# A decoder trunk kernel: the order of transposes and first projection products at a layer's start, and the place of the fetch of their weights

**Trace summary.** The page is one execution under the profiler, slowest core; times in us unless marked ns, Lnnn a source line. Parts: engine busy times, 40 slices in busy tenths (PEclk is TensorE's granted clock), DMA queues, the critical chain, the costliest instruction groups (busy, mean ns, idle before and its releaser), DMA issues.

```text
span 2557.8 us, 29586 instructions
## 1 busy us (share of the span) xinstructions
PE 2312.9 (90%) x10142; PEld 1285.4 (50%) x10142; DVE 1205.5 (47%) x2666; ACT 896.1 (35%) x1842; POOL 176.9 (7%) x355
## 2 busy tenths in 40 slices
PE   5999989788999999999589998997989999899993
PEld 3476434555665554444246654445656655444442
DVE  4435288876663341111333445788766623311115
ACT  2122278864552111111222313797645511111113
POOL 0000032000000000000200000410000000000002
PEclk9999999899999989999799999998999999899996
DMA  6110001220100059999710001014010010799995
GB/s 255 28 52 27 33 14 43 80 63 1 50 1 28 33 216 371 422 423 422 297 43 30 33 27 37 14 52 129 2 50 1 1 36 33 302 408 422 422 414 214
DMA packets 101106, 353.79 MB, mean 138 GB/s; under 512 B 20246, under 2 KB 39660, under 8 KB 76396
## 3 DMA queue, kind: packets, MB, share of 16 engines
q1 hardware_dynamic: 89456, 310.15, 31.2%
q0 software_dynamic: 11520, 41.95, 4.3%
HBM read 296.03 MB, written 55.91 MB: 138 GB/s over the span
## 4 chain that ended last, share of the span: by engine, by line
PE 62%; DVE 13%; issue 8%; DMA 8%; ACT 6%; POOL 1%; SPq 1%; PEldq 1%; PEld 1%; DVEq 0%; ACTq 0%; POOLq 0%
PE bank L802 10%; PE bank L1259 9%; PE bank L1152 9%; DMA w_ring<-in_expert_w_up 7%; PE bank L882 6%; PE bank L791 6%; PE bank L805 5%; PE bank L1280 4%; PE bank L914 4%; ACT group_arena L1540 3%; DVE group_arena L2006 2%; DVE residual L2385 1%; PE bank L1169 1%; PE bank L1214 1%; DVE group_arena L1781 1%
## 5 line engine op out<-in xcount | busy, mean ns | idle before, releaser
L802 PE MATMUL bank<-w_ring,normed_cols 128*128 128x260 f32 (+4 forms) x1280 | 436.9, 494 | 10.7 <-ACT heads_cols L1565 8.9
L802 PEld LDWEIGHTS bank<-w_ring,normed_cols 128*128 128x128 f32 x1280 | 239.4, 193 | 180.1 <-issue 153.4
L805 PE MATMUL bank<-normed_cols,w_ring 128*128 128x512 f32 x640 | 281.1, 599 | 7.1 <-ACT group_arena L1442 6.2
L791 PE MATMUL bank<-ident,group_arena 128*128 128x128 f32 (+1 forms) x1200 | 183.4, 295 | 113.6 <-DVE group_arena L1781 91.2
L1259 PE MATMUL bank<-w_ring,group_arena 128*128 128x512 f32 x512 | 227.5, 597 | 7.5 <-DMA w_ring<-in_expert_w_up 4.0
L1152 PE MATMUL bank<-w_ring,heads_cols 128*128 128x512 f32 x512 | 225.5, 595 | 2.0 <-DVEq L261 2.0
L791 PEld LDWEIGHTS bank<-ident,group_arena 128*128 128x128 f32 (+1 forms) x1200 | 146.7, 150 | 158.3 <-issue 80.4
L805 PEld LDWEIGHTS bank<-normed_cols,w_ring 128*128 128x128 f32 x640 | 122.0, 193 | 158.7 <-issue 150.8
L882 PE MATMUL bank<-group_arena 96*128 96x512 f32 (+7 forms) x384 | 155.8, 510 | 25.1 <-ACTq L1430 13.1
L1280 PE MATMUL bank<-heads_cols,group_arena 128*64 128x512 f32 (+1 forms) x512 | 173.8, 596 | 2.8 <-DVE group_arena L2344 2.8
L2344 DVE COPY group_arena<-bank 128x256 f32<-128x256 f32 x48 | 20.3, 424 | 320.9 <-PE bank L1267 320.9
(11 more groups left out here) (351 smaller groups left out, 3024.7 us busy)
## 6 DMA issues: line engine op xcount, KB each, us to landing
heads_cols<-in_expert_w_down SPq DMA_DIRECT2D x64, 1024.0 KB, 13.3
w_ring<-in_expert_w_gate SPq DMA_DIRECT2D x32, 1024.0 KB, 17.0
w_ring<-in_expert_w_up SPq DMA_DIRECT2D x32, 1024.0 KB, 19.1
normed_cols<-in_expert_w_gate SPq DMA_DIRECT2D x32, 1024.0 KB, 14.7
normed_cols<-in_expert_w_up SPq DMA_DIRECT2D x32, 1024.0 KB, 16.7
expert_rows<-group_arena SPq DMA_DIRECT2D x48, 512.0 KB, 13.5
w_ring<-in_w_in SPq DMA_DIRECT2D x6, 2048.0 KB, 9.0
expert_rows<-heads_cols SPq DMA_DIRECT2D x1, 8192.0 KB, 27.7
```

The source lines that it names most:

```text
L791: last = pe.transpose(bank(4 + r % 2)[0:rows, col:col + src.shape[0]], src, ident[0:src.shape[0], 0:src.shape[0]])
L802: m = pe.matmul(out[:, 0:width], HT[:, k, part * P:(part + 1) * P], w, start=(k == 0), stop=(k == K - 1))
L805: m = pe.matmul(out[0:width, :], w, HT[:, k, part * HALF:(part + 1) * HALF], start=(k == 0), stop=(k == K - 1))
```

**Timings so far.**

| | before |
|---|---|
| median of 3 runs | 2570.0 us (2562.78 to 2574.43) |
| profiled execution, time | 2559.61 us |
| its span, first to last instruction | 2557.8 us |
| mean granted TensorE clock | 0.964 of full |
| PE busy | 2312.9 us, 90% of the span |
| DVE, ACT, POOL busy | 1205.5, 896.1, 176.9 us |

**Task.**

```python
for l in range(DEPTH):
    h = rmsnorm(x, norm_mix[l])
    proj = h @ w_in[l]
    ...   # four parallel head groups: SSD scan, indexed sparse attention, latent attention, forgetting attention
    x = x + heads @ w_out[l]
    h2 = rmsnorm(x, norm_ffn[l]).reshape(b * s, D_MODEL)
    y_ffn = hier_moe(h2, ...)      # 32 experts, two for each token
    x = x + y_ffn.reshape(b, s, D_MODEL)
return rmsnorm(x, final_norm)
```

**Patch.**

`turn_normed` puts uses 0, 1 and 2 ahead of the turns of tiles 4, 5 and 6, and use 3 behind the turn of tile 7. Ahead of each of those three uses it waits until both blocks of the tile before are taken. `load_first` for the next layer moves from behind the wait for all stores to a place between the stores of units 21 and 22, with a wait for the last gate and up (`gu_done` at 24). Overflow units use weight buffer 2 instead of 0.

```diff
-                for i in range(QUAD_UNITS):
+                store_y(UNITS - QUAD_UNITS, unit_block(QUADS - 1, 0), 0)
+                sp.wait_ge(gu_done, UNITS)
+                with sp.If(l < DEPTH - 1):
+                    load_first(nc.s_assert_within(l + 1, 1, DEPTH - 1,
+                                                  skip_runtime_bounds_check_because="the branch has l + 1 < DEPTH"))
+                for i in range(1, QUAD_UNITS):
                     store_y(UNITS - QUAD_UNITS + i, unit_block(QUADS - 1, i), i)
...
-                        load_gu(which, 0)
+                        load_gu(which, OVER_W)
...
                 for s in range(QUAD_UNITS):
                     sp.wait_ge(y_out[s], 16 * QUADS)
-                with sp.If(l < DEPTH - 1):
-                    load_first(nc.s_assert_within(l + 1, 1, DEPTH - 1,
-                                                   skip_runtime_bounds_check_because="the branch has l + 1 < DEPTH"))
...
                 for t in range(T):
+                    if T // 2 <= t < T // 2 + FIRST_USES - 1:
+                        for r in (tr.n - 2, tr.n - 1):
+                            pe.wait_ge(tr_taken[r % 2], r // 2 + 1)
+                        then(t - T // 2)
                     pe.wait_ge(rows_normed, first + t + 1)
                     for b in range(0, K, 4):
                         turn([(i * P, P, normed[:, t, (b + i) * P:(b + i + 1) * P]) for i in range(4)])
-                    if t >= T // 2:
-                        then(t - T // 2)
+                    if t == T - 1:
+                        then(FIRST_USES - 1)
```

More of the change, by code:

```diff
@@ L510, in trunk @@
         UNIT_W = ((0,), (1,), (2, 3))
+        OVER_W = 2
         def gu_bank(s):
@@ L668, in _ @@
                         settled(sp, gu_done, u)
-                        load_gu(which, 0)
+                        load_gu(which, OVER_W)
                         settled(sp, dn_done, u)
-                        load_dn(which, 0)
+                        load_dn(which, OVER_W)
                         store_y(u, u, 0)
@@ L1314, in _ @@
                         turn_x_hi(j + UNITS, 0)
-                        gate_up(j + UNITS, UNIT_W[0], 0, j + (QUADS + 1))
+                        gate_up(j + UNITS, (OVER_W,), 0, j + (QUADS + 1))
                         turn_a(j + UNITS, 0)
-                        down(j + UNITS, UNIT_W[0], 0, j + (QUADS + 1))
+                        down(j + UNITS, (OVER_W,), 0, j + (QUADS + 1))
                 barrier(pe, PHASE["experts"])
```

**Predicted.** PE was taken to bound the kernel, holding 62% of the chain that ended last. Setup +2.4 and layer 0 +2.8 made +5.2 us on the median 2570.0, forecast 2575, range 2565 to 2584.

**After the run.** Change in run time: +0.24%.

The changed kernel takes 2577.23 us in the median of 12 runs against 2570.36 before (12 runs): ratio 1.0024, 95% interval 1.0014 to 1.0034, which is 3.6 to 8.7 us slower. The forecast was 2575, +5.2 us, within 0.5% of before.

The account below looks back on a forecast made before the run.

Parts of the forecast that it names:

- What the new waits cost: Setup and end of layer 0: uses 1 and 2 wait for copies, tile 7's turn starts later; +2.4 us each place.
- The branch: End of layer 0: waits standing on branches no longer hide branch and queue refill on PE; 0.25 us three times, +0.75.
- Rival C: End of layer 0: each branch costs an instruction fetch, 3.36 us, so 10.1 replaces 0.75, sum +14.6 us; chance 0.06.
- Where use 0 can start: End of layer 0: use 0 starts after tile 3's copies, ahead of the old turn of tile 4; -0.49 us.
- The stores behind the fetch: End of layer 0, SP's queue: the last store's data ends later behind the fetch, delaying GpSimd's gathers; +0.6 us.
- rival B: End of layer 0: the last store lands 2.6 us behind the fetch, +3 instead of +0.6, in all +8; chance 0.12.
- Relief: End of layer 0: with the 3 MB no longer among the gathers, tile 1's gather lands sooner; -0.45 us.
- rival E: End of layer 0: gathers were bandwidth-bound, so removing 3 MB is worth some 7.5 us, sum -1.8; chance 0.04.
- The clock: End of layer 0: TensorE's slow part at the lower clock stays alike as the packed stretch starts; 0 us.
- Rival D: Setup and end of layer 0: the clock falls in the five new gaps, slowing uses; +7.9 us, in all +13; chance 0.04.
- Use 0 in the setup: Setup: use 0 is released by the same copy as tile 4's turn was, starting at 33.7; no gain.
- Rival A: Both places: copies finish while the transposes' tails run, so +4.8 us would go and +0.4 be left; chance 0.12.

Follow-up runs that it names:

- e7: The kernel before plus only the waits of uses 1 and 2 for the copies of the tile just turned; ratio to before 1.0004 (0.9990 to 1.0017).
- e3: The changed kernel with the wait for copies kept only ahead of use 0, dropped for uses 1 and 2; ratio to before 1.0004 (0.9991 to 1.0018).
- e1: The changed kernel with the old order of turns and uses restored, the fetch in its new place; ratio to before 1.0000 (0.9989 to 1.0012).
- e2: The kernel before with only `turn_normed` changed to the new order and waits, fetch in its old place; ratio to before 1.0015 (1.0002 to 1.0028).
- e4: The changed kernel with the fetch moved ahead of the store of unit 21; ratio to before 1.0022 (1.0007 to 1.0038).
- e6: The kernel before, its old order kept, with the fetch ahead of the store of unit 21; ratio to before 0.9990 (0.9977 to 1.0003).
- e8: e6 plus unused identity products ahead of the turns of tiles 0 to 4 at a layer's end; ratio to before 0.9995 (0.9978 to 1.0011).
- e5: The changed kernel with the edits of e3 and e4 joined; ratio to before 1.0004 (0.9990 to 1.0018).
- e9: e8 plus unused identity products ahead of the turns of tiles 0 to 4 in the setup; ratio to before 0.9981 (0.9968 to 0.9994).

**Why the prediction was right, and where its terms were off.**

The direction, the place and the mechanism of the loss were as forecast, and its size, 6.2 us by the ratio, is one more than the 5.2. The two touched stretches of the profiles grew by more, 2.8 and 5.3 against the forecast's 2.4 and 2.8, so at the hand-over only half was foreseen. Of the signs named in advance, the waits, the missing gap on PE's sequencer, the full clock between uses and VectorE's wait at tile 1 (0.94, forecast 1.0) came out. Use 0 at 33.7 in the setup did not (32.77). From the first gather to use 3's end it took 3.48 us longer, where 2 to 3 were forecast. Term by term:

- **What the new waits cost** (1.84 and 1.90, with the turns of tiles 6 and 7 in all +2.4 twice): right. Measured in the changed kernel 1.88 in the setup, 2.22 with the branches at the hand-over, 0.61 and 0.50 for the neighbouring turns. e7 makes them appear with nothing else changed, e3 makes them vanish.
- **The branch** (0.25 each, 0.75 in all): near. Use 0 starts 0.48 behind its copies where 0.11 was reckoned, uses 1 and 2 0.27: 0.37 + 2 x 0.16 = 0.69. That all of this is the branch is argued, not shown: in the setup, where no branch stands, uses 1 and 2 start 0.14 behind their copies, which leaves 0.13 for each, and why use 0 pays more stays open. Rival C, a fetch of instructions for each, is out.
The Trainium skill (Advanced Engine Details and Errata, Control Flow Timing) gives about 108 ns for a compare-and-branch. The 0.13 to 0.16 of uses 1 and 2 agree roughly, the 0.37 of use 0 doesn't.
- **Where use 0 can start** (-0.49): right without the branch; with it the net is -0.12.
- **The stores behind the fetch** (+0.6): this term was mis-sized; 1.6 to 1.9 in three kernels (6.01, 6.11, 5.85 against 4.22), as near to the forecast itself as to rival B. The working held for the fetch and for the bytes. The fetch landed 10.9 us behind its issue (1245.07 to 1256), as reckoned. Nearly all of the last store's data was through at about 1257.7, 3.3 behind the last copy, where before it was 2.9 (1249.05): +0.4. What failed is the step that took the 16 DMA engines for one evenly filled pipe. The last window with data of the store before (first line), and the last two after:

```profile
1249.00:1250.00 1.00, 0.00 (x0) 0.00 (x0) 0.00 (x0) 0.00 (x0) 0.00 (x0) 0.73 0.06 21
...
1257.00:1258.00 1.00, 0.00 (x0) 0.00 (x0) 0.00 (x0) 0.00 (x0) 0.00 (x0) 0.71 0.59 238
1258.00:1259.00 1.00, 0.00 (x0) 0.00 (x0) 0.00 (x0) 0.00 (x0) 0.00 (x0) 0.50 0.07 29
```

(In the order of the columns of the earlier trace rows: the last two are the share of the 16 DMA engines and GB/s.) Read in quarters of a microsecond, the 0.06 of before all lies in the first quarter. After, the share stays between 0.04 and 0.08 in each quarter from 1257.75 to 1259, and one engine of 16 is a share of 0.06. So one engine still had its part of the last store to move, over a microsecond behind the others, and the store landed only at 1255.18 + 4.40 = 1259.58. The traces of e1 and e3 have the same tail, 1.2 to 1.8 us long; that of e2, whose fetch stands elsewhere, has none. Which engine it is and why it falls behind the traces don't show. That the last store waits behind the fetch was right, and e4, in which only the fetch's place differs, has it land on time.
- **Relief** (-0.45): not borne out as a number, though these two profiles alone would seem to (-0.30). I took layer 1 as a control for layer 0, one execution each. In the kernels with the fetch among the gathers the stretch from the first gather to tile 1's combine takes 10.53, 10.75 and 10.26, in those without 9.60 to 11.05, in layer 1, where nothing is fetched, 9.80 to 10.52 in all eleven. Its own scatter is as large as the relief. That it is no 7 us (rival E) holds.
- **The clock** (0): off by +0.96 at the hand-over and +1.11 in the setup, in these two profiles. The extra time of turn and first use at the lower level is, at the hand-over, 1.4, 1.6, 2.0 and 2.2 us in the four kernels with the old order and 1.7 to 2.5 in the five with the new. Before's was the shortest seen and that of the changed kernel nearly the longest, which makes +0.96 of the difference of these two profiles. In the setup it is 1.7 to 2.9 in the five kernels that keep the old order there without added products (before, e1, e6, e7, e8), and 2.2 to 3.1 in the five with the new. The ranges overlap at both places, so most of it is scatter; whether the new order adds some tenths on average, these runs can't say. Rival D, a clock that falls in the gaps of one microsecond, is out: every use behind such a gap took 7.10 to 7.13, against 7.03.
- **Use 0 in the setup** (no gain forecast, 33.7): it came 0.95 earlier, which nearly cancels the 1.11 of the clock there. It isn't the order: e2, e4 and e5 have the same order and start use 0 at 33.63 to 33.66, as forecast. In those the turn of tile 2 took 1.94 us; in the changed kernel and e3 it took 1.06 to 1.07, and use 0 starts at 32.77 and 32.78; e1, with 1.51 in between, starts the turn of tile 4 at 33.32. So the clock at tile 2's turn, ahead of anything that the change touches, decides it, as far as these profiles show. That the setup's total came near the forecast is in this part luck.
- **Rival A**, waits hidden by the copies, is out by the rows above.

The two local sums, 2.8 and 5.3, make 8.1 us, at the upper part of the ratio's 3.6 to 8.7. Taking 1 us for the luck of the clock off, 7 are left, near the 6.2; that is an estimate. The whole times alone tell little: only the three kernels with the new order and its waits have intervals wholly above 1 (changed 1.0024, e2 1.0015, e4 1.0022), and only e9 has one wholly below. The split into terms rests on the rows of one profile for each kernel.

**What to carry to other kernels.**

An instruction that is moved into idle time takes its waits with it: ask for which data each one waits really, and let only the first of a group wait for what all of them need. Of the 2.66 us for which PE idles ahead of each turn of this hand-over, the moved work could fill only the half microsecond between "tile 3 copied" and "tile 4 normed", and started so late behind the copy that 0.12 was left of it; read the start and end of the gap before moving anything. A prefetch is put on a shared queue ahead of the last store that others wait for only if its bytes are through before that store is issued; one step earlier cost nothing here, where the place chosen cost 1.8 us, most of it through one DMA engine that was behind the others.

**What the runs showed that I had not expected.**

- A few unused bf16 products in PE's idle time shorten both places: in the kernel before the granted clock is 0.50 over the whole of 1256 to 1286, as in the stretch shown in the earlier trace rows, and keeping PE busy there is worth 1.5 us, in the setup 2.8 (34.00 against 36.8). Together with the early fetch the whole time gained 0.19% (0.06 to 0.32); what share of this the products have isn't shown, since e8 alone (0.9995) gained nothing that shows.
- In the setup of the kernel before the granted clock reads 1.00 while transposes run at half pace (1.94 us for eight in the earlier trace rows, 1.06 in e9). In the changed kernel it reads 1.00 from 20 to 25 us, with transposes of 1.94 too, and 0.50 only from 30 to 38. So near the start of these profiles the column can't be trusted; the instructions' own duration can.
- After a gap of 4.8 to 5.4 us at the layer's change the first use takes 8.6 to 10.2 us in the eleven kernels, another 1.6 to 3.2 us that none of them addressed.
